# Decoder trunk on eight cores: seven weight chunks in the room of x, values weighted in four batches, ordered first loads, other homes in SBUF

### What is the reference?

```python
D_MODEL, SEQ, N_META, HEAD_DIM, D_FF = 1024, 1024, 16, 64, 4096   # 8 heads, conv and pool 256 wide
def reference(x, meta_tokens, g_mix, w_in, w_conv, w_pool, pool_scale, w_out, g_mlp, w_up, w_down, g_final):
    h = concat([meta, x], axis=1)                       # 1040 rows
    u = rms_norm(h, g_mix) @ w_in                       # 2560 columns
    c_b, c_c, c_x, p_in, q, k, v = split(u)
    y_conv = c_b * causal_dwconv(c_c * c_x, w_conv)     # width 3
    y_pool = multiscale_pool(p_in, w_pool, pool_scale)  # windows 2, 4, 8, 16
    y_attn = stick_breaking_attention(q, k, v)
    h = h + concat([y_conv, y_pool, y_attn]) @ w_out
    m = rms_norm(h, g_mlp) @ w_up
    h = h + square(relu(m)) @ w_down
    return rms_norm(h, g_final)[:, N_META:]
# attention of one block of 128 rows: z = q k^T / 8, then
#   between = suffix sums over keys of log_sigmoid(-z); a = exp(log_sigmoid(z) + between); a @ v
```

### What does the change do?

- `XT` and `RING` begin at 128 modulo 256 bytes; the value weights get a row step and start that follow those of x.
- Seven chunks are loaded into the `lo` half of their own `rc` slot and split in place; they wait for the keys' projections instead of for a raw slot.
- Attention weights `a` get five homes, and `weigh` runs in four batches of 3, 4, 3 and 4 slots; convolution steps are spread one slot further, output steps start a slot later.
- The first loads wait for one another in a set order; the second x slice comes in two parts; the first slice's matmuls run four blocks at a time.
- The last group's down product is made in three pieces (512, 256, 256 columns), the store in three pieces on two queues.

```diff
+LAST_CUTS = [(0, 512), (512, 256), (768, 256)]
+LAST_BANKS = (5, 6, 1)
+OUT_CUTS = [(0, 352), (352, 288), (640, 384)]
+LINE = 256
+WV_STEP = ATTN + LP % (LINE // 4)
+    cursor[0] += (LINE // 2 - cursor[0]) % LINE
     XT = region(2 * KT * LP * 4)
...
+    cursor[0] += (LINE // 2 - cursor[0]) % LINE
     RING = region(3 * 2 * CW * 4)
...
-    wv_hi = at("wv_hi", [P, KT, ATTN], F32R, AR)
+    wv_hi_rows = at("wv_hi", [P, KT, WV_STEP], F32R, AR + N_META * 4)
...
+    raw += [at(f"raw{15 + i}", [P, CW], F32, XT + i * HI_LO + HI_LO // 2) for i in range(RING_C)]
-    RAW_AT = DEEP_AT + 1
+    RAW_AT = DEEP_AT + RING_C
-    RAW_DEEP = (4, 5, 6, 11, 12, 13, 14, 0, 1, 2, 7, 8, 9, 10, 3)
+    RAW_DEEP = (4, 5, 6, 0, 1, 2, 3, 11, 12, 13, 14, 7, 8, 9, 10)
+    IN_PLACE = 15
...
+        if DEEP_AT <= n < RAW_AT:
+            return IN_PLACE + n - DEEP_AT
...
+                elif raw_slot(n) >= IN_PLACE:
+                    sp_eng.wait_ge(proj_ready, UNIT_CONV)
...
-    X_PARTS = [...] + [(k, 0, LP) for k in range(1, KT)]
+    X_PARTS = [...] + [(1, 0, LP - BANK), (1, LP - BANK, BANK)]
+    X_PARTS += [(k, 0, LP) for k in range(2, KT)]
+    A_HOME = (0, 1, 2, 0, 1, 2, 3, 4, 0, 1, 3, 4, 0, 1)
+    WEIGH_AT = {3: (0, 1, 2), NT: (3, 4, 5, 6), 10: (7, 8, 9), SLOTS: (10, 11, 12, 13)}
-    SHARES = {-1: 12, 0: 12, 1: 12, 2: 12, 3: 8, 4: 8, 5: 8, 6: 8, 7: 8, 8: 8}
-    OUT_SLOTS = {0: 10, 1: 11, 2: 12, 3: 13}
+    SHARES = {-1: 12, 0: 12, 1: 12, 2: 12, 3: 8, 4: 8, 5: 6, 6: 6, 7: 6, 8: 6, 9: 8}
+    OUT_SLOTS = {0: 11, 1: 12, 2: 13}
...
             load_x(FIRST)
-            for j in range(1, V_CHUNKS):
-                load_chunk(j)
-                load_x(FIRST + 2 * j - 1)
-                load_x(FIRST + 2 * j)
+            load_x(FIRST + 1)
+            sp_eng.wait_ge(x_loaded[FIRST - 1], 16)
+            load_chunk(1)
+            sp_eng.wait_ge(x_loaded[FIRST], 16)
+            load_x(part_of(2))
+            sp_eng.wait_ge(raw_loaded[1], 16)
+            load_x(part_of(3))
+            sp_eng.wait_ge(x_loaded[part_of(2)], 16)
+            load_chunk(2)
+            load_x(part_of(4))
+            sp_eng.wait_ge(x_loaded[part_of(3)], 16)
+            for i in range(ROW_RING):
+                load_row(i)
+                if i == 1:
+                    load_chunk(3)
+                if i < 3:
+                    load_x(part_of(5 + i))
+            load_row(ROW_RING)
...
+            for blocks in (range(NB // 2), range(NB // 2, NB)):
+                for i, (x, w, x_done, w_done) in enumerate(...):
+                    pe.wait_ge(w_done, 1)
+                    for b in blocks:
+                        pe.wait_ge(x_done, part_of(0, keys(b).stop) + 1)
+                        nc.tensor.matmul(psum[:, b, :], xt_hl[:, x, 0, keys(b)], w[:, 0, :], start=(i == 0), stop=False)
...
-                if s >= 1:
-                    weigh(s - 1)
+                for t in WEIGH_AT.get(s, ()):
+                    weigh(t)
...
-            weigh(SLOTS - 1)
+            for t in WEIGH_AT[SLOTS]:
+                weigh(t)
+            for n in range(2):
+                mix_out(3, n)
...
+            def finish(part):
+                c0, w = LAST_CUTS[part]
+                for j in range(4):
+                    n = chunk_of("down", FG - 1, j)
+                    wait_chunk(n)
+                    hi, lo = parts(n)
+                    for i, (m, x) in enumerate(((mt_hi, hi), (mt_hi, lo), (mt_lo, hi))):
+                        ins = nc.tensor.matmul(psum[:, LAST_BANKS[part], 0:w], m[:, (FG - 1) % 2, j * P:(j + 1) * P], x[:, c0:c0 + w],
+                                               start=(part == 2 and j == 0 and i == 0), stop=(j == 3 and i == 2), skip_group_check=True)
+                ins.then_inc(sum_ready, 1)
...
-            down(FG - 2, (0, 1))
-            for d in range(2):
-                down(FG - 1, (d,))
+            down(FG - 2)
+            pe.wait_ge(mt_lo_made, FG)
+            for part in range(len(LAST_CUTS)):
+                finish(part)
```

More of the change, by code:

```diff
@@ L115, in trunk @@
     row = [at(f"row{i}", [P, D], F32, VR + i * D * 4) for i in range(ROW_RING)]
-    wv_hi = at("wv_hi", [P, KT, ATTN], F32R, AR)
-    wv_lo = at("wv_lo", [P, KT, ATTN], F32R, AR + KT * ATTN * 4)
+    wv_hi_rows = at("wv_hi", [P, KT, WV_STEP], F32R, AR + N_META * 4)
+    wv_lo_rows = at("wv_lo", [P, KT, WV_STEP], F32R, AR + N_META * 4 + KT * WV_STEP * 4)
+    wv_hi, wv_lo = wv_hi_rows[:, :, 0:ATTN], wv_lo_rows[:, :, 0:ATTN]
     v_all = at("v_all", [P, NB + 1, ATTN], F32, VR)
@@ L149, in trunk @@
     q_tok = at("q_tok", [P, ATTN], F32, o + 16384)
-    a_buf = at("a_buf", [P, 2, BANK], F32, o + 16384)
+    a_buf = [at(f"a_buf{i}", [P, BANK], F32, i) for i in (o + 16384, o + 18432, KR + 2 * KHALF - BANK * 4, o + 24576, o + 26624)]
     later = at("later", [P, 2, 2, PW], F32, o + 20480)
@@ L181, in trunk @@
     feat_mixed = at("feat_mixed", [P, 2, 4, P], F32R, FEAT)
-    feat_attn = [at("feat_attn0", [P, 2, 2, P], F32R, o + 2240), at("feat_attn1", [P, 2, 2, P], F32R, FEAT + 2 * 4 * P * 4)]
+    feat_attn = [at("feat_attn0", [P, 2, 2, P], F32R, o + 9 * LINE), at("feat_attn1", [P, 2, 2, P], F32R, FEAT + 2 * 4 * P * 4)]
     ring_b = [(at(f"rb_hi{i}", [P, CW], F32R, RING + i * 8192), at(f"rb_lo{i}", [P, CW], F32R, RING + i * 8192 + 4096))
@@ L235, in parts @@
     def parts(n):
-        if n < V_CHUNKS:
-            return tuple(w[:, 2 * n:2 * n + 2, :].rearrange("p k n -> p (k n)") for w in (wv_hi, wv_lo))
         hi, lo = ring_b[n % RING_B] if n < DEEP_AT else ring_deep[(n - DEEP_AT) % RING_DEEP]
@@ L247, in trunk, with part_of @@
     UNIT_CONV = UNITS.index(("cc", 0))
-    X_PARTS = [(0, 0, HEAD_X), (0, HEAD_X, 256), (0, HEAD_X + 256, LP - HEAD_X - 256)] + [(k, 0, LP) for k in range(1, KT)]
+    X_PARTS = [(0, 0, HEAD_X), (0, HEAD_X, 256), (0, HEAD_X + 256, LP - HEAD_X - 256)] + [(1, 0, LP - BANK), (1, LP - BANK, BANK)]
+    X_PARTS += [(k, 0, LP) for k in range(2, KT)]
     FIRST = sum(k == 0 for k, _, _ in X_PARTS)
     WARM_STEPS = 10
+    ROWS_AFTER = {Q_AT: (5, 6), Q_AT + 1: (7, 8), Q_AT + 2: (9,)}
+    def part_of(k, c=LP):
+        return next(n for n, (kk, c0, w) in enumerate(X_PARTS) if kk == k and c <= c0 + w)
     def value_raw(k):
@@ L291, in piece, with home_free @@
         return view[0:rows(b), o:o + width(b)]
+    A_HOME = (0, 1, 2, 0, 1, 2, 3, 4, 0, 1, 3, 4, 0, 1)
+    WEIGH_AT = {3: (0, 1, 2), NT: (3, 4, 5, 6), 10: (7, 8, 9), SLOTS: (10, 11, 12, 13)}
+    def home_free(t):
+        return max((i for i in range(t) if A_HOME[i] == A_HOME[t]), default=-1) + 1
     def both(view, t, b):
@@ L390, in trunk @@
             sem("gained"), sem("stored"))
-        o_made = [sem("o_made0"), sem("o_made1")]
+        o_made = [sem("o_made0"), sem("o_made1"), sem("o_made2")]
         def used(n):
@@ L449, in _ @@
                 sp_eng.dma_start(pool_w[r:r + HD, g // 2, r:r + HD], w_pool[g]).then_inc(map_loaded, 16)
-            for i in range(ROW_RING):
-                load_row(i)
             for n in range(Q_AT, CHUNKS):
                 load_chunk(n)
[L454 to L457, removed]
+                for i in ROWS_AFTER.get(n, ()):
+                    load_row(i)
+                if n == RAW_AT + 10:
                     sp_eng.wait_ge(proj_free, len(UNITS))
@@ L462, in _ @@
                     sp_eng.dma_start(g_final_b[:], g_final.partition_broadcast(P)).then_inc(g_final_loaded, 16)
-            for n in range(2):
+            for n, (c0, w) in enumerate(OUT_CUTS[:2]):
                 sp_eng.wait_ge(o_made[n], 1)
-                sp_eng.dma_start(out[:, n * BANK:(n + 1) * BANK], o_buf[:, n * BANK:(n + 1) * BANK]).then_inc(stored, 16)
-            sp_eng.wait_ge(stored, 32)
+                sp_eng.dma_start(out[:, c0:c0 + w], o_buf[:, c0:c0 + w]).then_inc(stored, 16)
+            sp_eng.wait_ge(stored, 16 * len(OUT_CUTS))
         @block.gpsimd
@@ L552, in split_hi @@
                     act.wait_ge(*used(n - RING_DEEP))
-                elif n >= DEEP_AT:
-                    act.wait_ge(proj_ready, len(UNITS))
-                elif n >= Q_AT + RING_B:
+                elif Q_AT + RING_B <= n < DEEP_AT:
                     act.wait_ge(*used(ring_turn(n)))
@@ L568, in _ @@
             for k in range(KT):
+                if k >= 5:
+                    square(k - 5)
                 if k == 1 or k and k % 2 == 0:
@@ L577, in _ @@
                     nc.scalar.activation(xt_hl[:, 0, k, c0:c0 + w], x_part(i), ACT.Copy, scale=x_gain(k)).then_inc(x_hi_done, 1)
-            for i in range(ROW_RING):
+            for i in (ROW_RING - 1, ROW_RING):
                 square(i)
             split_hi(4)
-            for i in range(ROW_RING, ROWS):
+            for i in range(ROW_RING + 1, ROWS):
                 square(i)
@@ L656, in weights @@
                 act.wait_ge(s_ready, t + 1)
-                if t >= 2:
-                    act.wait_ge(a_used, t - 1)
+                if home_free(t):
+                    act.wait_ge(a_used, home_free(t))
```

(73 more changed lines are left out.)

### What did one profiled run look like?

One profiled execution on the slowest core, in us unless ns is written; L12 is line 12 of the kernel. 1 busy time (PEld: TensorE's weight loads), 2 busy tenths in 40 slices (PEclk: granted clock), 3 DMA queues, 4 the chain that ended last, 5 costly groups with the idle time before them and its releaser, 6 DMA issues.

```text
span 280.1 us, 3919 instructions; the slowest of 8 cores (274.5 to 280.1 us)
## 1 busy us (share of the span) xinstructions
PE 268.7 (96%) x1472; PEld 219.5 (78%) x1472; DVE 177.6 (63%) x242; ACT 169.0 (60%) x238; POOL 24.8 (9%) x42
## 2 busy tenths in 40 slices
PE   7799999999999999999999999999999999999991
PEld 2578888779999999999879656678888888877750
DVE  3367612537843116448964456998999788778883
ACT  3376576854302055155536676679989778678862
POOL 5000000002011013131232310000000000000000
PEclk9979999999999999999999999999999999999998
DMA  5999999639902000001380599999999999999701
GB/s 159 264 322 307 317 264 281 219 115 260 357 20 75 2 0 0 2 0 56 107 289 3 171 262 305 349 335 319 304 318 345 316 318 305 343 338 334 286 10 75
DMA packets 17075, 59.19 MB, mean 211 GB/s; under 512 B 2320, under 2 KB 2448, under 8 KB 17056
## 3 DMA queue, kind: packets, MB, share of 16 engines
q1 hardware_dynamic: 17056, 58.94, 66.2%
HBM read 58.41 MB, written 0.52 MB: 210 GB/s over the span
## 4 chain that ended last, share of the span: by engine, by line
PE 73%; DMA 18%; DVE 4%; ACT 3%; issue 1%; ACTq 0%; DVEq 0%
PE psum L1137 19%; PE psum L1035 14%; DMA raw<-w_all 14%; PE psum L1285 10%; PE psum L1308 5%; PE psum L1122 5%; PE psum L1231 3%; PE psum L1182 3%; PE psum L1214 3%; DMA x_raw<-xt 2%; DVE rc_lo L751 2%; PE psum L1168 2%; PE psum L1199 2%; PE psum L1083 2%; PE psum L1164 2%; DMA head<-head 1%
## 5 line engine op out<-in xcount | busy, mean ns | idle before, releaser
L751 DVE TENSOR_TENSOR rc_lo<-raw,rc_hi 128x1024 fp32r<-128x1024 f32 x49 | 57.8, 1221 | 13.5 <-ACT rc_hi L557 13.3
L557 ACT ACTIVATE rc_hi<-raw 128x1024 fp32r<-128x1024 f32 x49 | 49.8, 1052 | 8.0 <-DMA raw<-w_all 7.9
L1137 PE MATMUL psum<-xt_hl,rb_hi 128*128 128x320 f32 (+2 forms) x224 | 51.3, 317 | 0.2 <-DVE k_tail L833 0.2
L751 DVE TENSOR_TENSOR rb_lo<-raw,rb_hi 128x1024 fp32r<-128x1024 f32 x33 | 39.7, 1222 | 14.5 <-ACT rb_hi L557 14.0
L557 ACT ACTIVATE rb_hi<-raw 128x1024 fp32r<-128x1024 f32 x33 | 34.2, 1055 | 12.1 <-PE psum L1137 7.5
L1137 PEld LDWEIGHTS psum<-xt_hl,rb_hi 128*128 128x128 f32 x224 | 37.9, 188 | 0.6 <-issue 0.4
L1035 PE MATMUL psum<-wv_hi,xt_hl 128*128 128x512 f32 x112 | 36.4, 406 | 1.8 <-DVE xt_hl L768 1.8
L1137 PE MATMUL psum<-xt_hl,rb_lo 128*128 128x320 f32 (+2 forms) x112 | 35.3, 315 | 0.0
L1035 PEld LDWEIGHTS psum<-wv_hi,xt_hl 128*128 128x128 f32 x112 | 21.8, 194 | 7.2 <-issue 2.2
L661 ACT ACTIVATE a_buf<-psum 128x384 f32<-128x384 f32 (+5 forms) x14 | 7.1, 504 | 27.9 <-PE psum L1199 23.4
L1035 PE MATMUL psum<-wv_lo,xt_hl 128*128 128x512 f32 x56 | 22.5, 401 | 0.0
(11 more groups left out here) (194 smaller groups left out, 480.3 us busy)
## 6 DMA issues: line engine op xcount, KB each, us to landing
raw<-w_all SPq DMA_DIRECT2D x91, 512.0 KB, 15.7
row<-x_rows SPq DMA_DIRECT2D x9, 512.0 KB, 6.3
x_raw<-xt SPq DMA_DIRECT2D x7, 520.0 KB, 11.0
x_tok<-x_rows SPq DMA_DIRECT2D x1, 512.0 KB, 5.3
g_final_b<-g_final SPq DMA_DIRECT2D x1, 512.0 KB, 15.1
out<-o_buf SPq DMA_DIRECT2D x2, 256.0 KB, 2.2
head<-head SPq DMA_DIRECT2D x1, 396.0 KB, 3.8
x_raw<-xt SPq DMA_DIRECT2D x1, 256.0 KB, 4.8
```

Source lines behind the costliest of these rows:

```text
L557: nc.scalar.activation(parts(n)[0], raw[raw_slot(n)][:], ACT.Copy).then_inc(hi_done, 1)
L751: nc.vector.tensor_tensor(lo, raw[raw_slot(n)][:], hi.bitcast(F32), ALU.subtract).then_inc(lo_done, 1)
L1137: ins = nc.tensor.matmul(dst, w, x, start=(k == 0 and i == 0), stop=(k == KT - 1 and i == len(passes) - 1))
```

### How fast was the old version?

| what | slowest core |
|---|---|
| TensorE matmul busy | 268.7 us (96%) |
| VectorE, ScalarE busy | 177.6 us (63%), 169.0 us (60%) |
| chain that ended last | PE 73%, DMA 18%, VectorE 4%, ScalarE 3% |
| of the chain, weight loads | 14% |
| spans of the cores | 274.5 to 280.1 us |
| granted TensorE clock, mean of each core | 0.989 to 0.996 |
| DMA moved | 59.19 MB, 211 GB/s over the span |

### What was expected?

TensorE, 96% busy, was taken to bound the kernel. 278.9 - 2.5 - 1.2 - 2 - 0.5 - 0.6 gave about 272 us, and a narrower spread of the cores 271.5 us, range 268.0 to 275.2.

### Did it help?

The kernel now needs 4.6% more time.

The changed kernel takes 291.59 us (median; 291.48 to 291.74) beside 279.07 us: ratio 1.0463, 95% interval 1.0411 to 1.0515. I had forecast 271.5 us. A median here is over all runs and a ratio only over those in which neither die was much slower than the other, so the two can differ a little. The granted clock is the share of 2.4 GHz that TensorE is given.

A forecast was written before the change was run, and what follows sets the result against it.

The forecast's parts named there:

- first step: Opening: about 5 us of TensorE time lost; ordered loads, a split second slice and half the blocks at a time give back 2.5 us.
- other terms: The savings forecast outside the opening: homes 1.2 us, MLP 2 us, attention 0.5 us, end 0.6 us.
- homes: Aligned x, ring and value-weight addresses: some 120 MLP matmuls gain 6 ns each, the value stage a little; 1.2 us.
- MLP: MLP stage: six more chunks loaded ahead while the DMA is idle make TensorE the limit again; 2 us.
- attention: Attention stage: batches keep the matmul count and TensorE hardly waits there; 0.5 us.
- end: Kernel's end: halving the last sum and its square saves 0.7 us, 256-column matmuls cost 0.15; counted as 0.6 us.
- The way out I named: Opening's waits between loads starve TensorE by 4 us, earlier weight loads merely stall later: 280 us; slower given 0.02.

### Why was the prediction wrong?

**Main cause.** The forecast of 271.5 us failed in its first step: an opening without idle time would give back 2.5 us. That took the matmul's 0.227 us as fixed. With the first loads ordered and the first slice in two halves, TensorE ran without a pause, and on most cores the granted clock fell to 0.81 at 10 to 13 us and stayed there until 172 to 174 us: 262.6 ns a matmul in the value stage, against 226 ns on a core that kept its clock. In the profiled run the cores that fell took 287.6 to 289.9 us, the two that did not 276.1 and 277.7. A single wait of TensorE put between the halves of the first slice, 1.1 to 2.1 us long, with everything else as changed, took 279.25 us on a chip where the changed kernel took 291.83. So taking the last pause out of the opening brings the fall on most cores. The later stages and the alignment do not: both are as changed in the run with the wait, and with the old homes and no wait the kernel took 291.93 us on that chip. How the pause acts is not shown. It is not a condition for each core: cores without one kept the clock, and two cores of the kernel before, which pauses, lost it in one of thirteen runs on that chip.

**The row sums.** Without the fall the opening still gains nothing, which I did not see either. The gain itself was there: on the two cores at full clock the values end at 50.2 and 50.3 us, against 51.5 to 54.6 us on the cores of the kernel before, 2.2 us earlier in the mean, beside 2.5 forecast. But I followed the weights and x, and not the row loads that moved behind them: a wait of 6.0 us that the forecast put at nothing. On core 4 the last row is squared at 50.9 instead of 42.8 us, the copies of the values out of PSUM wait for the row sums, TensorE waits for the first copies, and the next 16 matmuls take 6.34 us instead of 3.70, so the keys begin at 69.46 instead of 62.44 us. With the last five rows loaded ahead of the second query chunk (and the first slice over eight blocks) the wait was 0.9 to 3.7 us and the kernel took 277.51 us beside 279.23 for the kernel before. What was left of the wait hung, on core 4, on a query chunk that ScalarE splits before the copies: it landed only at 52.0 us. With the opening alone put into the kernel before, it took 285.59 us beside 280.39.

**What was right.** The other terms, 4.3 us in sum (homes 1.2, MLP 2, attention 0.5, end 0.6), held as a sum: with the old opening put back the ratio is 0.9797, 2.0% or about 5.7 us of 280.39. From the keys to the end, core 4 went from 275.5 - 62.44 = 213.1 us to 277.7 - 69.46 = 208.2. The split was off, so the sum came out partly by luck. From the keys to the MLP's first product (176.28 before, 180.10 after) it is 3.2 us, more than the 0.5 I gave the batches. The homes have no part in it: the stretch is 110.7 us with the old homes too (113.8 in the kernel before, with or without the new opening), so the batches and the new order of the slots made it. From there to the end it is 1.6 us, where MLP, end and the MLP's share of the homes had some 3.3. The end gave next to nothing: from the first sum of the last product to the end of a core's span it is 8.4 to 8.8 us before and 8.3 to 8.7 after. The homes did what was said of them: on all cores a 24-matmul piece of the MLP takes 5.44 to 5.60 us with the old homes and 5.44 to 5.51 with the new. The DMA left the MLP's chain on every core of the profiled run; with the old opening put back it was still there on one core of eight, the slowest (274.6 us, the others 271.3 to 272.5). In the prediction's own rows the opening lost 54.59 - 4.62 - 44, about 6 us and not 5, which changes none of its terms.

**The way out I named.** I gave a slower kernel 2%, and named waits between loads that starve TensorE. The main loss came from the opposite: the loads were early enough to leave it no pause.

**The level of 0.81.** The granted clock fell to 0.81, and 512 columns in 262.6 ns are 1.95 GHz. By this level the trace agrees with the Trainium skill, page "TensorE: Matmul & The Clock Gate", section "Part 1: The HAM clock gate", which describes a peak-current limiter that takes a whole die to 13/16 of the clock, 1.95 GHz. In two points the measurement differs and decides: cores fell in pairs (2 and 3 alone in one run of the old homes), not by dies, and the page's advice to budget 1.95 GHz for sustained matmuls on all cores does not fit the kernel before, whose eight cores ran at 0.989 to 0.996.

**Open.** On one chip the opening left the clock alone twice, both times with the old homes (281.42 and 285.59 us, none of 14 runs fell); on another the old homes lost it in five of five. Whether that chip is more lenient, or the homes matter there, was not tried: the changed kernel itself was not timed beside them. Nor do the runs show how short a pause would do, whether it acts on its own core or through the load of all eight, why the clock returned where it did, or why two runs fell further, to a mean of about 0.83 on some cores (304.98 and 305.69 us).

### What carries over to other kernels?

Before closing TensorE's last idle moment on all cores at once, read the granted clock of each core beside the time, and compare cores of one run with each other: two unaffected cores in the profile told more than the page of the slowest. When a stage is moved forward, follow every input of its end, here the row sums, not only those of its start. A change made of many parts is best run with its riskiest part undone: here that alone stood between +4.6% and, on another chip, -2.0%.

### What did the hardware show?

- The granted clock has a third value, 0.81, between 0.50 and 1.00. It came during unbroken matmuls at 10 to 13 us, lasted some 160 us, and in all 21 runs in which the mean clock of some cores fell below 0.92 whole pairs of neighbouring cores did.
- A wait costs twice: after TensorE had stood still for 6.0 us, the clock was 0.78 in the mean from 58 to 66 us (0.50, the level of 1.2 GHz, until 60), and 16 matmuls took 6.34 instead of 3.70 us.
- 256-column matmuls started every 0.12 us, against 0.227 for 512 columns (core 4, 269.08 to 271.84 us), so cutting twelve of the last product's matmuls in two cost 24 x 0.12 - 12 x 0.227, about 0.16 us.
